# The last all-token tiles and the spectral stage of a hybrid trunk put into one block, with the last scans behind the last fold and the squared decay as an exponential

## The diff under test

Both stages share one block, and the memory of the second stage is laid out so that its first buffers don't overlap what the scans still use. The lags' folds 0 to 3 and the low part of the transform table go from VectorE to GpSimd; folds 0 and 1 may start with the last eight tiles. The tables and first lags are loaded at the last root instead of at the last scan. TensorE interleaves filter halves, the last two turns and the token blocks. VectorE runs the two scans of the last channel tile (t = 3) behind the last fold, each after the low part of a turned block. The split of the branch inputs moves from the head of the stage to filter 2 (ScalarE) and to blocks 2 and 3 (GpSimd). In all four channel tiles the squared decay a^2 is exp(-16 ...) on ScalarE, into `h`, instead of a product on VectorE. The diff is shown without changes of indentation, and the body of the scan, which moves into a function unchanged, is left out where it is removed.

```diff
         mod = sb(top, "mod", [P, 2 * KD, 2])
-        decay = sb(top, "decay", [P, NB * SLOTS, 2])
+        decay = sb(top, "decay", [P, NB * SLOTS, 3])
         agate = sb(top, "agate", [P, NB, OWN])
...
                     st(v.tensor_scalar(decay[:, :, 1], sp[:, 3, :], 8.0, None, ALU.mult))
+                    st(v.tensor_scalar(decay[:, :, 2], sp[:, 3, :], -16.0, None, ALU.mult))
                     for s in range(6, 14):
...
+        lag_fold = sem("lag_fold")
+        stages = ExitStack()
         def load_tables(sp_):
...
-            lv = sb(cx, "lv", [P, NB, 5 + 2 * SLOTS])
-            hv = sb(cx, "hv", [P, NB, 12])
             BANKS, GBANKS = 5, 2
+            pg = ps(cx, "pg", [P, GBANKS, CH])
             pb = ps(cx, "pb", [P, BANKS, CH])
-            pg = ps(cx, "pg", [P, GBANKS, CH])
...
             INPUTS = [(S_CF, LC, L), (S_ALL, L // 2, 0), (S_ALL + L // 2, L // 2, L // 2), (S_CB, LC, L), (S_OF, OWN, L + LC), (S_OB, OWN, L + LC)]
-            with nc.Block() as block:
+            def bank(i):
+                return (i + BANKS - 1) % BANKS
+            def turn_blocks(pe, n, pw=pw, folded=fold_done):
+                i = n % 2
+                pe.wait_ge(folded, n + 1)
+                after(pe, wsl_done, n)
+                for t in range(NB):
+                    mm = pe.transpose(pw[:, t * P:(t + 1) * P], wx[:, 1, t, i * P:(i + 1) * P], ident[:, :])
+                mm.then_inc(wt_mm, 1)
+            def turned_high(act, n, pw=pw):
+                act.wait_ge(wt_mm, n + 1)
+                after(act, w_out[n % 2], 32 * (n // 2))
+                nc.scalar.copy(wsh[:, n % 2, :].bitcast(F32R), pw[:, :]).then_inc(wsh_done, 1)
+            def turned_low(dve, n, pw=pw):
+                dve.wait_ge(wsh_done, n + 1)
+                after(dve, w_out[n % 2], 32 * (n // 2))
+                nc.vector.tensor_tensor(wsl[:, n % 2, :].bitcast(F32R), pw[:, :], wsh[:, n % 2, :], ALU.subtract).then_inc(wsl_done, 1)
+            def scan(dve, t, backward):
+                v = nc.vector
+                st = dve_steps.on(dve)
+                fw, bw = slice(0, S_ALL + L - OWN), slice(S_OF - 1, S_ALL + OWN - 1, -1)
+                if not backward:
+                    st(v.tensor_tensor_scan(th[:, fw], rg[:, fw], ig[:, fw], 0.0, ALU.mult, ALU.add))
+                    return
+                st(v.tensor_tensor_scan(h[:, bw], rg[:, bw], ig[:, bw], 0.0, ALU.mult, ALU.add))
+                dve_steps.add(v.tensor_tensor(pick[:, 0, :], th[:, OWN - 1:S_ALL + L - OWN:OWN], hot[:, :], ALU.mult))
+                st(v.tensor_tensor(pick[:, 1, :], h[:, S_ALL + OWN:S_OF:OWN], hot[:, :], ALU.mult))
+                st(v.tensor_reduce(state[:, :], pick[:, :, :], mybir.AxisListType.X, ALU.add))
+                of, ob = slice(S_OF, S_OB), slice(LS - 1, S_OB - 1, -1)
+                dve_steps.add(v.tensor_tensor_scan(th[:, of], rg[:, of], ig[:, of], state[:, 0:1], ALU.mult, ALU.add))
+                st(v.tensor_tensor_scan(h[:, ob], rg[:, ob], ig[:, ob], state[:, 1:2], ALU.mult, ALU.add))
+                st(v.tensor_tensor(th[:, of], th[:, of], h[:, S_OB:LS], ALU.add))
+                v.tensor_tensor(agate[:, t, :], agate[:, t, :], th[:, of], ALU.mult).then_inc(ya_done, 1)
+            LAST_TURNS = (2 * NCH - 2, 2 * NCH - 1)
+            block = stages.enter_context(nc.Block())
             @block.sync
...
                     if what == "turn":
+                        if n == LAST_TURNS[0]:
+                            for i in range(4, 8):
+                                sp_.wait_ge(lag_fold, 2 * (i // 2 - 1))
+                                load_lags(sp_, i)
                         store_w(n)
-                        if what == "scan" and n == (NB - 1, 0):
+                    if what == "root" and n == (NB - 1, 1):
                         sp_.wait_ge(ix_done, NIX * NB)
                         sp_.wait_ge(gate_mm, SEGS * NB)
                         load_tables(sp_)
                         for i in range(4):
                             load_lags(sp_, i)
-                    for s in range(2):
-                        sp_.wait_ge(w_out[s], 32 * NCH)
                 sp_.wait_ge(row_in[0], 96)
...
                             x = slice(k * P, (k + 1) * P)
-                                mm = three(pe, pb[:, i % BANKS, 0:CI], wh[:, s, x], wl[:, s, x], uh[:, q % 2, k, :], ul[:, q % 2, k, :], k == 0, k == KD - 1)
+                            mm = three(pe, pb[:, bank(i), 0:CI], wh[:, s, x], wl[:, s, x], uh[:, q % 2, k, :], ul[:, q % 2, k, :], k == 0, k == KD - 1)
                         mm.then_inc(all_mm, 1)
...
                             mm.then_inc(gate_mm, 1)
-                        elif what == "turn":
-                            q, i = divmod(n, 2)
-                            pe.wait_ge(fold_done, n + 1)
-                            after(pe, wsl_done, n)
-                            for t in range(NB):
-                                mm = pe.transpose(pw[:, t * P:(t + 1) * P], wx[:, 1, t, i * P:(i + 1) * P], ident[:, :])
-                            mm.then_inc(wt_mm, 1)
+                    elif what == "turn" and n not in LAST_TURNS:
+                        turn_blocks(pe, n)
...
                             tap, bias, at = hv[:, t, 3 + 3 * c:4 + 3 * c], hv[:, t, 10 + c:11 + c], 1
-                            s_.activation(cb[:, i % 4, :], pb[:, i % BANKS, at:at + CO], ACT.Identity, bias=bias, scale=tap).then_inc(tap_done, 1)
+                        s_.activation(cb[:, i % 4, :], pb[:, bank(i), at:at + CO], ACT.Identity, bias=bias, scale=tap).then_inc(tap_done, 1)
                     elif what == "gate" and n >= 8:
                         act.wait_ge(row_mm, n)
                         s_.copy((mod_row, gate_row)[n - 8], pg[:, :, :].rearrange("p a b -> p (a b)")).then_inc(row_done, 1)
-                        elif what == "turn":
-                            act.wait_ge(wt_mm, n + 1)
-                            after(act, w_out[n % 2], 32 * (n // 2))
-                            s_.copy(wsh[:, n % 2, :].bitcast(F32R), pw[:, :]).then_inc(wsh_done, 1)
+                    elif what == "turn" and n not in LAST_TURNS:
+                        turned_high(act, n)
                     elif what == "gates":
...
                         act.wait_ge(act_steps.sem, act_steps.n)
+                        act.wait_ge(row_mm, 8)
+                        for m in range(EACH * o, EACH * (o + 1)):
+                            act_steps.add(s_.activation(h[:, segment(m)], rg[:, segment(m)], ACT.Exp,
+                                                        scale=decay[:, SLOTS * t + PARAM[m]:SLOTS * t + PARAM[m] + 1, 2]))
+                        act.wait_ge(act_steps.sem, act_steps.n)
                         for m in range(EACH * o, EACH * (o + 1)):
...
                         for at, tap in taps:
-                                ins = v.scalar_tensor_tensor(o, pb[:, i % BANKS, at:at + CO], tap, o, ALU.mult, ALU.add)
+                            ins = v.scalar_tensor_tensor(o, pb[:, bank(i), at:at + CO], tap, o, ALU.mult, ALU.add)
                             if at < 3:
...
                                 v.tensor_tensor(wx[:, 1, :, P:CO], first, second, ALU.subtract).then_inc(fold_done, 1)
-                        elif what == "turn":
-                            dve.wait_ge(wsh_done, n + 1)
-                            after(dve, w_out[n % 2], 32 * (n // 2))
-                            v.tensor_tensor(wsl[:, n % 2, :].bitcast(F32R), pw[:, :], wsh[:, n % 2, :], ALU.subtract).then_inc(wsl_done, 1)
+                    elif what == "turn" and n not in LAST_TURNS:
+                        turned_low(dve, n)
                     elif what == "decay":
                         t, o = n
                         dve.wait_ge(a_done, PARTS * t + o + 1)
-                            dve.wait_ge(row_mm, 8)
-                            st(v.tensor_tensor(h[:, part(o)], rg[:, part(o)], rg[:, part(o)], ALU.mult))
                         v.scalar_tensor_tensor(th[:, part(o)], h[:, part(o)], 1.0, th[:, part(o)], ALU.add, ALU.mult).then_inc(sq_ready, 1)
                     elif what == "root":
                         t, o = n
                         dve.wait_ge(root_done, PARTS * t + o + 1)
                         dve.wait_ge(ix_done, NIX * (t + 1))
                         st(v.tensor_tensor(ig[:, part(o)], ig[:, part(o)], th[:, part(o)], ALU.mult))
-                        elif what == "scan":
...
+                    elif what == "scan" and n[0] < NB - 1:
+                        scan(dve, *n)
         ya = agate
...
             HR, NPR, GR = 3, 4, 6
-            folds = sb(cx, "folds", [P, GR, 512])
+            folds = [sb(cx, "folds", [P, 512]) for _ in range(3)]
+            spec = [sb(cx, "spec", [P, NM, 512])]
+            folds.append(None)
+            folds.append(sb(cx, "folds", [P, 512]))
+            folds[3] = sb(cx, "folds", [P, 512])
+            tabh = sb(cx, "tabh", [P, CH], F32R)
```

(178 more changed lines are left out.)

438 lines of the change are left out of this document (187 added, 251 removed).

## The computation

```python
def rglru_coeffs(x, w_a, b_a, w_x, b_x, lam):
    ...
    r = jax.nn.sigmoid(jnp.einsum('blgi,gij->blgj', xh, w_a).reshape(bsz, length, D_LRU) + b_a)
    i = jax.nn.sigmoid(jnp.einsum('blgi,gij->blgj', xh, w_x).reshape(bsz, length, D_LRU) + b_x)
    log_a = -LRU_C * r.astype(jnp.float32) * jax.nn.softplus(-lam.astype(jnp.float32))
    a = jnp.exp(log_a)
    b = jnp.sqrt(-jnp.expm1(2.0 * log_a)) * (i * x).astype(jnp.float32)
    return a, b
# branch A: h_t = a_t * h_{t-1} + b_t, forward and backward over 2048 tokens, each after a scan over 256 context tokens

def hyena_mix(z, conv_w, conv_b, h_fwd, h_bwd, d_skip):
    z = dwconv_centred(z, conv_w, conv_b)            # width 3
    x0, x1, v = jnp.split(z, 3, axis=-1)
    w = x1 * v
    y = long_conv_bidir(w, h_fwd, h_bwd).astype(w.dtype) + d_skip * w
    return x0 * y
```

## The kernel as it stood

| what | value |
|---|---|
| median of 3 runs | 1027.75 us |
| the profiled execution's own time | 1037.8 us |
| span of its slowest core (5) | 1036.0 us |
| spans of the 8 cores | 1008.6 to 1036.0 us |
| mean granted TensorE clock, core 5 | 0.904 |
| busy TensorE / VectorE / ScalarE / GpSimd | 891.0 / 642.5 / 506.1 / 392.2 us |

### Its profile

The page is one execution under the profiler, slowest core; times in us unless marked ns, Lnnn a source line. Parts: engine busy times, 40 slices in busy tenths (PEclk is TensorE's granted clock), DMA queues, the critical chain, the costliest instruction groups (busy, mean ns, idle before and its releaser), DMA issues. The chain is left out here.

```text
span 1036.0 us, 15671 instructions; the slowest of 8 cores (1008.6 to 1036.0 us)
## 1 busy us (share of the span) xinstructions
PE 891.0 (86%) x5732; PEld 757.5 (73%) x5732; DVE 642.5 (62%) x1136; ACT 506.1 (49%) x987; POOL 392.2 (38%) x290
## 2 busy tenths in 40 slices
PE   4578889899999999889898979989799728996785
PEld 1238878788888888878897978888799724555784
DVE  4845972772761634244455297695894975997576
ACT  5536844643555748343445744826647311323451
POOL 0345311241241524463443331512514012687582
PEclk9858998778889999999998989989899968998998
DMA  8946644552553826479655241332411225851581
GB/s 261 348 169 227 200 155 123 175 170 82 179 178 118 254 84 217 146 235 295 207 153 145 72 133 33 104 131 62 153 52 42 100 79 191 267 177 44 161 250 41
DMA packets 89450, 161.01 MB, mean 155 GB/s; under 512 B 9496, under 2 KB 53338, under 8 KB 88221
## 3 DMA queue, kind: packets, MB, share of 16 engines
q1 hardware_dynamic: 87646, 154.24, 46.9%
q0 software_dynamic: 1728, 5.77, 1.4%
HBM read 127.47 MB, written 32.51 MB: 154 GB/s over the span
## 5 line engine op out<-in xcount | busy, mean ns | idle before, releaser
L164 PE MATMUL pb<-uh,wh 128*128 128x260 f32 x768 | 227.6, 296 | 8.7 <-POOL ul L1311 6.4
L166 PE MATMUL pb<-uh,wl 128*128 128x260 f32 x768 | 221.4, 288 | 0.0
L165 PE MATMUL pb<-ul,wh 128*128 128x260 f32 x768 | 221.3, 288 | 0.0
L164 PE MATMUL pp<-uh,wh 128*128 128x256 f32 (+2 forms) x544 | 181.4, 333 | 12.0 <-DVE wl L945 8.7
L165 PE MATMUL pp<-ul,wh 128*128 128x256 f32 (+2 forms) x544 | 176.0, 323 | 0.0
L166 PE MATMUL pp<-uh,wl 128*128 128x256 f32 (+2 forms) x544 | 175.9, 323 | 0.0
L1311 POOL TENSOR_TENSOR ul<-ur,uh 128x260 fp32r<-128x260 f32 x120 | 93.6, 804 | 200.0 <-DVE uh L1456 101.2
L164 PEld LDWEIGHTS pb<-uh,wh 128*128 128x128 f32 x768 | 149.7, 195 | 14.0 <-DVE wl L1450 8.6
L165 PEld LDWEIGHTS pb<-ul,wh 128*128 128x128 f32 x768 | 149.9, 195 | 0.6 <-issue 0.2
L166 PEld LDWEIGHTS pb<-uh,wl 128*128 128x128 f32 x768 | 149.4, 195 | 0.0
L762 POOL TENSOR_TENSOR wl<-wide,wh 128x1024 fp32r<-128x1024 f32 x28 | 68.2, 2435 | 180.8 <-ACT wh L855 180.8
(11 more groups left out here) (270 smaller groups left out, 1742.3 us busy)
## 6 DMA issues: line engine op xcount, KB each, us to landing
wide<-in_w_in SPq DMA_DIRECT2D x58, 512.0 KB, 5.1
ur<-u_dram SPq DMA_DIRECT2D x60, 260.0 KB, 3.3
wm<-in_w_mod SPq DMA_DIRECT2D x8, 1024.0 KB, 10.3
wide<-in_x SPq DMA_DIRECT2D x16, 512.0 KB, 4.6
u_dram<-tok SPq DMA_DIRECT2D x32, 256.0 KB, 2.7
bm<-in_bias SPq DMA_DIRECT2D x8, 768.0 KB, 5.3
wide<-in_near SPq DMA_DIRECT2D x10, 512.0 KB, 7.8
wide<-in_lru_gate SPq DMA_DIRECT2D x8, 640.0 KB, 6.0
```

What stands on the lines that cost most here:

```text
L164: pe.matmul(bank, wh, xh, start=first, stop=False)
L165: pe.matmul(bank, wh, xl, start=False, stop=False)
L166: return pe.matmul(bank, wl, xh, start=False, stop=last)
```

## Forecast, written ahead of the run

VectorE was taken to limit the hole between the all-token matmuls and the first product, TensorE the stretch behind it. Gains of 17 and 2 us, less 3, with 0 for the square, gave about 16 us: 1011.5 us, range 1004 to 1019.

## Measured

The kernel now needs 0.72% less time.

The changed kernel took 1020.19 us (median of 6 runs, 1017.97 to 1023.72) beside 1027.36 us (6 runs) of the kernel before: ratio 0.9928, 95% interval 0.9910 to 0.9946, 7.2 us faster by the medians. That is just above the upper end of the forecast range. On another chip the ratio of the same two kernels was 0.9864 (0.9825 to 0.9904); more on this with the experiments. Ratios are of undisturbed executions alone, medians of all, so that a ratio is not always the quotient of the medians beside it.

What follows compares the result with a forecast made beforehand.

Steps and rivals of the forecast that it cites:

- neither engine ends the waits of the all-token tiles, so I count 0: All-token tiles: moving the square from VectorE (1.87 us each, three per channel tile) to ScalarE exponentials gains 0.
- first product 17 us earlier: Between last all-token matmul and spectral stage: VectorE's first product of spectra at about 852 us instead of 869.
- the second product gains some 2 us more: Start of spectral loop: TensorE already has filters of blocks 1 and half of 2, gaining some 2 us more.
- 3 us off for the clock and a dense stretch: Spectral stage: 3 us deducted, as TensorE may not hold clock 1.00 and VectorE and GpSimd share a dense stretch.
- The strongest way to be slower: Channel tiles: doubled exponentials delay ScalarE's taps until TensorE lacks banks, and the transform's clock falls: over 20 us; slower 0.03.

## Review

### Why the prediction missed: the square's zero and the seam's seventeen

The forecast was 1011.5 us (1004 to 1019), 16 us faster: 17 from the seam between the last all-token tile and the spectral stage, 2 more at the second product, 3 back for clock and crowding, and nothing from the squared decay. The kernel got faster, by 7.2 us (ratio 0.9928, interval 0.9910 to 0.9946), and by more on a second chip (0.9864, 0.9825 to 0.9904). In the traces, where the change acts, the sum was 13.4 us by three parts, where the forecast had the square at nothing and the seam nearly twice too large.

**The cause of the measured gain.** Two things. The seam, from the last tap (ScalarE's first step in the convolution of the last all-token tile) to VectorE's first product of spectra, shrank from 35.1 to 25.9 us with the joined block, in which filters, lag folds and turns overlap with the scans; with the square put back on VectorE it stayed at 25.2, and with the exponential alone in the kernel before it was 35.2. How much of it the block's missing end, the moved scans and the folds on GpSimd gave each was not measured. The last 64 all-token tiles shrank from 274.1 to 267.9 us, since VectorE no longer squares the decay. The spectral loop, from the first to the last product of spectra, gave back 2.0 us (73.3 to 75.3).

**The step "neither engine ends the waits of the all-token tiles, so I count 0" failed.** TensorE did not wait ahead of the matmuls of a tile, but between the tiles stand the turns of the token blocks (small transposes), which wait for VectorE's folds: 19.5 us in four waits of up to 5.0 us from 560 to 800 us of core 1, one for each channel tile. Ahead of such a fold VectorE was busy without a gap, and the square (three a channel tile, of 1.2 to 3.2 us) stood in that queue. With only the exponential put into the kernel before, these waits fell to 12.7 us, while those for the split of a turned block grew from 0.6 to 5.2; in the mean of the eight cores all of TensorE's waits there fell from 29.4 to 25.8 us, the time at the low clock (0.50) from 26.5 or 23.0 in the two traces of the kernel before to 14.9, and the 64 tiles took 267.8 us. That kernel had a ratio of 0.9946 (0.9914 to 0.9978). With the square put back into the changed kernel they took 274.8 us. The part is thus worth 5 to 7 us, with the joined block or without it. ScalarE's added 20 us of exponentials cost nothing visible.

**The step "first product 17 us earlier" was right in its direction and nearly twice too large: it was 9.2 us.** Forecast were 18 us from the last matmul of the tiles to the first product; on core 5 it was 26.6. VectorE folded 2.8 us behind the last matmul, as forecast (3). From there to the end of the first split it was 7.0 us instead of 2.5, the chain from that split to the last gate took 13.4 instead of 12.5, and the first product then waited 3.4 us instead of none. Three things were left out:
- The load of the first token block is issued in program order behind the stores of the last two turned blocks, and the last of these waits for a split behind the forward scan. TensorE sat 5.16 us and then ran that block at the low clock, which the forecast had said would go; VectorE waited 3.40 us with its scans done. With the loads put ahead of the stores the seam was 22.1 us, 3.0 to 3.8 less, and VectorE no longer waited.
- The first turn stands behind a filter half on TensorE, and that half waited 2.35 us for GpSimd's first folds, so VectorE waited 5.00 us for the turned block. With the turns ahead as well, the seam was 21.2 us, only 0.9 less, as the scans then ran longer.
- GpSimd's folds, moved there from VectorE, run beside the scans. The pick behind the backward scan took 1.04 us instead of 0.17, a scan 4.70 or 5.09 instead of 4.41. The chain from the first split's end to the last gate took 13.4 us on core 5, and 14.8 on core 1 with the turns ahead. The Trainium skill, SBUF — State Buffer, Who interferes with whom, says that a VectorE instruction with two SBUF inputs contends with a GpSimd instruction that reads SBUF. The scan and the pick have two, and the trace agrees: GpSimd's last two folds took 8.47 us beside the two scans, where four of them took 5.00 us ahead of the scans. They ended at 846.14 us, and the pick that had started at 845.12 ended at 846.16.

**The step "the second product gains some 2 us more" failed:** it came 9.4 to 9.8 us behind the first in the eight cores, and 9.6 before, so it gained nothing.

**The step "3 us off for the clock and a dense stretch" held in kind.** With the 2 us forecast for the second product the loop was to lose 1 us, and it lost 2.0. TensorE held 0.99 from 852 to 890, then waited 4.2 us for products that stood behind two folds (5.64 us) and the split of the inverse table (3.37 us) on VectorE, and the clock was 0.83 from 890 to 910. Before, it was 1.00 from 869 to 936.

**The sum** came near in the traces (13.4 against 16) by luck: the 5 to 7 us of the square, counted as nothing, stood against the 8 us too many of the seam. The median on the first chip fell by less, 7.2 us. The two parts measured apart (the exponential alone 0.9946, the block with the square on VectorE 0.9938) multiply to 0.9884, which is 12 us. Why the first chip showed only 7.2 is open. Cores 4 and 5 had stretches at a granted clock of 0.81 in the first traces of both kernels, ahead of the all-token stage. In five of the six executions of the changed kernel there two cores had a mean granted clock of 0.911 to 0.917, and the sixth was the fastest, at 1017.97 us; for the kernel before the clocks of those executions are not known. On the second chip, among executions with no core's mean clock below 0.92, the medians differ by 12.6 us.

**The strongest way to be slower**, ScalarE's taps held back until TensorE runs out of banks, did not come: among TensorE's waits in the last 64 tiles none is for a bank that a tap still held, though ScalarE had 20 us more.

### What to carry to other kernels

An engine's slack is read at every instruction of the engine that ends last, not at its costliest group: four small turns, each with a wait of about 5 us, made 24 us of VectorE's squares worth 5 to 7 us of the time. When two stages are joined, follow each queue through the seam, the one that issues transfers too: a load whose data are long there can stand behind a store that waits for the slowest chain. Work moved off VectorE to GpSimd was not free for VectorE here where the two ran side by side.

### What the runs showed of the hardware

- VectorE and GpSimd slowed each other: a pair of GpSimd folds of 128x512 took 8.47 us beside two scans, and 2.96 us just before; the pick of 128x8 that started within the second fold ended with it, 1.04 us long instead of 0.17. With the turns ahead a split of 128x512 on GpSimd took 5.38 us beside a scan that took 5.09 instead of 4.41.
- A pause of about 5 us on TensorE cost twice: the token block behind it had a spacing of 0.43 us a matmul (granted clock 0.56 from 845 to 852, near the lower of its levels, 1.2 GHz; then 0.99 from 852 to 890). With the loads ahead of the stores, and so no such pause, the same block had 0.23.
- Beside 0.50 and 1.00 two cores, 4 and 5, showed a granted clock of 0.81 for 154 us before and 122 us in the changed kernel, early in the first traces, while cores 6 and 7 of the same die had none; no core had any in the six later traces.
